# Attention of a hybrid encoder layer as one sequence of 32 head-pair steps, with separate bias tables, split copies of the output weights, and the norm rows fetched through ScalarE's queue

### What does this kernel compute?

```python
def reference(x, attn_norm_g, w_in, a_q_norm_g, ..., w1, b1, w2, b2):
    hn = rms_norm(x, attn_norm_g[i])
    proj = hn @ w_in[i]
    qa, ka, va, qb, kb, vb = jnp.split(proj, splits, axis=-1)
    out_a = windowed_sink_gqa(qa..., ka..., va..., a_sinks[i], slopes_a)   # 8 q heads, 2 kv heads, +-128 tokens, a sink logit per head
    out_b = dilated_attention(qb..., kb..., vb..., slopes_b)               # 8 heads, (window, dilation) = (128,1), (512,4), (2048,16), merged
    x = x + jnp.concatenate([out_a, out_b], axis=-1) @ w_out[i]
    hf = rms_norm(x, ffn_norm_g[i])
    x = x + moe_ffn(hf, w_router[i], b_router[i], w1[i], b1[i], w2[i], b2[i])
```

### What does the change do?

- Attention of all engines is written as one sequence of 32 pairs of units (64 units): scores, exponentials and values run across the ends of iterations with the same lead as inside them, where before each iteration ended empty.
- `q_st` and `k_st` are gone; TensorE reads `qta`, `qtb`, `kta` and `ktb` directly.
- Group B's bias tables have a place of their own (`table_b`); group A's are computed for the 384 columns in use only. GpSimd makes tables in the order A0, A0, B2, A1, A1, B2, B3, B3.
- The reciprocal of the denominators and the two normalisations of a head pair are put one, two and four units into the next head pair on VectorE.
- All negated sinks are made by one instruction in place of copies in each iteration.
- The high parts of the output weights are copied in 16 pieces of 512 columns, one after every second B unit; GpSimd makes all four low parts after its tables.
- The two rows of norm gains are fetched from ScalarE's queue at its start.
- The loops of PE and ACT over attention are unrolled in the program.

```diff
+        table_b = at("table_b", [P, 2, 2, 896], F32, r1 + 90 * KB + 16384)
-        own_sinks = at("own_sinks", [P, 4], F32, r1 + 89088)
+        own_sinks = at("own_sinks", [P, AQ], F32, r1 + 89088)
...
-        q_st = at("q_st", [P, 2, SEQ], F32, r2 + 32768)
-        k_st = at("k_st", [P, 2, SEQ], F32, r2 + 16384)
...
         def _(sp):
...
-            for n, g in enumerate((attn_norm_g, ffn_norm_g)):
-                sp.dma_start(gains_in_rows[n * ND:(n + 1) * ND, :], g.rearrange("o (k p) -> (o k) p", p=P)
-                             ).then_inc(gains_in, 16)
...
+            def bias_tables(kind, it, s):
+                cols = slice(256, 640) if kind == "a" else slice(0, 896)
+                if it % 2:
+                    pool.wait_ge(scores_read, it * 16 + 8 * s + 8)
                 for hh in range(2):
                     head = it * 4 + 2 * s + hh
+                    to = (table if kind == "a" else table_b)[:, s, hh, cols]
+                    scaled[0] += 1
+                    pool.tensor_scalar(to, dist[:, cols], nslope[:, head:head + 1], None, ALU.mult).then_inc(bias_scaled, 1)
+                    pool.wait_ge(bias_scaled, scaled[0])
+                    pool.tensor_tensor(to, to, logs[:, 0 if kind == "a" else 1, cols], ALU.add
+                                       ).then_inc(bias_ready[kind == "b"], 1)
...
+            bias_tables("a", 0, 0)
+            bias_tables("a", 0, 1)
             pool.wait_ge(qkv_done, 20)
+            bias_tables("b", 2, 0)
+            bias_tables("a", 1, 0)
+            bias_tables("a", 1, 1)
+            bias_tables("b", 2, 1)
+            bias_tables("b", 3, 0)
+            bias_tables("b", 3, 1)
+            for c in range(4):
...
+                pool.wait_ge(wout_hi_done, 4 * (c + 1))
+                pool.tensor_tensor(w_lo[:, low, :], raw[:, low, :], hi.bitcast(F32), ALU.subtract).then_inc(wout_lo_done, 1)
...
         def _(act):
+            for n, g in enumerate((attn_norm_g, ffn_norm_g)):
+                act.dma_start(gains_in_rows[n * ND:(n + 1) * ND, :], g.rearrange("o (k p) -> (o k) p", p=P)
+                              ).then_inc(gains_in, 16)
...
+            for n in range(LEAD):
+                exp_unit(*kind_of(n))
+            for n in range(4 * 16):
+                kind, it, u = kind_of(n)
+                if n + LEAD < 4 * 16:
+                    exp_unit(*kind_of(n + LEAD))
+                if u % 2 == 0:
+                    copy_unit(kind, it, u)
+                if kind == "a" and u == 8:
+                    sink_exp(it, 0)
+                if it in (1, 2) and u == 0:
+                    sink_exp(it - 1, 1)
+                if kind == "b" and u % 2 == 1:
+                    hi, loaded, _lo = wout_split(it, u // 8)
+                    piece = slice((u // 2) % 4 * 512, ((u // 2) % 4 + 1) * 512)
+                    act.wait_ge(wout_in, 16)
+                    act.activation(hi[:, piece], loaded[:, piece], ACT.Copy).then_inc(wout_hi_done, 1)
...
             dve.sem_inc(lo_done, 4)
+            for n in range(LEAD):
+                softmax_part(n)
+            for n in range(4 * 16):
+                kind, it, u = "a" if n < 32 else "b", n // 16, n % 16
+                if u % 2 == 1:
+                    copy_unit(kind, it, u)
+                if n + LEAD < 4 * 16:
+                    softmax_part(n + LEAD)
+                before_it, before_s = (it, 0) if u >= 8 else (it - 1, 1)
+                if before_it >= 0:
+                    before_kind = "a" if before_it < 2 else "b"
+                    if u % UN == 1:
+                        invert(before_kind, before_it, before_s)
+                    elif u % UN in (2, 4):
+                        normalise(before_kind, before_it, before_s, (u % UN // 2 - 1,))
+            invert("b", 3, 1)
+            normalise("b", 3, 1, (0, 1))
...
-                if u % UN == 0:
-                    pe.wait_ge(staged, (it * 2 + s + 1) if kind == "a" else (it * 4 + 2 * s - 2))
+                if u == 0 and it in (0, 2):
+                    pe.wait_ge(qkt_copied[0], 3 if kind == "a" else 7)
+                    pe.wait_ge(qkt_copied[1], 2 if kind == "a" else 6)
...
-                kt = kta[:, :] if kind == "a" else k_st[:, s, :]
+                r = it * 2 + s
+                qt = qta[:, r, :] if kind == "a" else qtb[:, r - 4, :]
+                kt = kta[:, :] if kind == "a" else ktb[:, r - 4, :]
...
+            score_pair(*pair(0))
+            score_pair(*pair(1))
+            for n in range(4 * 8):
+                kind, it, p = pair(n)
+                turn(kind, it, 2 * p)
+                turn(kind, it, 2 * p + 1)
+                if n >= 1:
+                    kind, it, p = pair(n - 1)
+                    values(kind, it, 2 * p)
+                    values(kind, it, 2 * p + 1)
+                if n + 2 < 4 * 8:
+                    score_pair(*pair(n + 2))
+            values("b", 3, 14)
+            values("b", 3, 15)
```

More of the change, by code:

```diff
@@ L249, in layer @@
         delta_ready, tables_ready = sem("delta_ready"), sem("tables_ready")
-        staged, bias_ready = sem("staged"), sem("bias_ready")
+        bias_ready = [sem("bias_a_ready"), sem("bias_b_ready")]
         scored, scores_read, exp_done = sem("scored"), sem("scores_read"), sem("exp_done")
@@ L473, in stage @@
                 for hh in range(2):
                     head = it * 4 + 2 * s + hh
[L475 to L479, removed]
@@ L481, in _ @@
-            pool.wait_ge(qkt_copied[0], 3)
-            pool.wait_ge(qkt_copied[1], 2)
+                    to = (table if kind == "a" else table_b)[:, s, hh, cols]
[4 more added lines that the diff above has]
+                                       ).then_inc(bias_ready[kind == "b"], 1)
@@ L483, in _ @@
+            scaled = [0]
             pool.wait_ge(tables_ready, 1)
             pool.wait_ge(pool_step, 3 + 2 * NP)
[L485 to L489, removed]
-            pool.wait_ge(qkv_done, 20)
[L491 to L499, removed]
+            bias_tables("a", 0, 0)
@@ new lines, in _ @@
+            bias_tables("a", 0, 1)
+            pool.wait_ge(qkv_done, 20)
+            bias_tables("b", 2, 0)
[5 more added lines that the diff above has]
+            for c in range(4):
+                it, j = 2 + c // 2, c % 2
+                low = it + 2 * j
+                hi = (wout_hi_last if j else w_lo)[:, it - 2, :]
+                pool.wait_ge(wout_hi_done, 4 * (c + 1))
+                pool.tensor_tensor(w_lo[:, low, :], raw[:, low, :], hi.bitcast(F32), ALU.subtract).then_inc(wout_lo_done, 1)
@@ L644, in sink_exp, with kind_of @@
                                ).then_inc(sink_e_ready, 1)
[L646 to L666, removed]
+            def kind_of(n):
+                return "a" if n < 32 else "b", n // 16, n % 16
+            for n in range(LEAD):
[15 more added lines that the diff above has]
+                    act.activation(hi[:, piece], loaded[:, piece], ACT.Copy).then_inc(wout_hi_done, 1)
             for t in range(NT):
@@ L899, in score_unit @@
                 if u % UN < 2:
-                    dve.wait_ge(bias_ready, it * 4 + 2 * s + hh + 1)
+                    dve.wait_ge(bias_ready[kind == "b"], (it % 2) * 4 + 2 * s + hh + 1)
                 dve.wait_ge(scored, units)
@@ L905, in score_unit @@
                                              in1=table[:, s, hh, off:off + w], scale=-1.0,
-                                             scalar=own_sinks[:, 2 * s + hh:2 * s + hh + 1], op0=ALU.add, op1=ALU.min,
+                                             scalar=own_sinks[:, it * 4 + 2 * s + hh:it * 4 + 2 * s + hh + 1], op0=ALU.add, op1=ALU.min,
                                              accum_out=neg_max[:, u:u + 1]).then_inc(scores_read, 1)
@@ L909, in score_unit @@
                     dve.tensor_tensor_reduce(out=probs[:, u % 4, 0:w], in0=bank(u % 4)[:, 0:w],
-                                             in1=table[:, s, hh, off:off + w], scale=-1.0, scalar=3e38,
+                                             in1=table_b[:, s, hh, off:off + w], scale=-1.0, scalar=3e38,
                                              op0=ALU.add, op1=ALU.min, accum_out=neg_max[:, u:u + 1]
@@ L922, in sink_gap @@
                 dve.wait_ge(scores_read, it * 16 + 8 * s + 8 + 16)
-                two = own_sinks[:, 2 * s:2 * s + 2].unsqueeze(1).to_broadcast([P, NT, 2])
+                two = own_sinks[:, it * 4 + 2 * s:it * 4 + 2 * s + 2].unsqueeze(1).to_broadcast([P, NT, 2])
                 dve.tensor_tensor(sink_d[:, 8 * s:8 * s + 8].rearrange("p (i h) -> p i h", h=2),
@@ L926, in sink_gap, with invert @@
                                   ).then_inc(sink_d_ready, 1)
-            def normalise(kind, it, s):
+            def invert(kind, it, s):
                 u8 = slice(8 * s, 8 * s + 8)
@@ L935, in normalise @@
                 dve.reciprocal(recip[:, u8], den[:, u8]).then_inc(recip_ready, 1)
+            def normalise(kind, it, s, heads):
+                u8 = slice(8 * s, 8 * s + 8)
```

(31 more changed lines are left out.)

### Where does the old version spend its time?

The page is one execution under the profiler, slowest core; times in us unless marked ns, Lnnn a source line. Parts: engine busy times, 40 slices in busy tenths (PEclk is TensorE's granted clock), DMA queues, the critical chain, the costliest instruction groups (busy, mean ns, idle before and its releaser), DMA issues.

```text
span 1537.2 us, 21381 instructions
## 1 busy us (share of the span) xinstructions
PE 1470.3 (96%) x7240; PEld 1193.3 (78%) x7240; DVE 1226.7 (80%) x1222; ACT 996.3 (65%) x828; POOL 375.7 (24%) x231
## 2 busy tenths in 40 slices
PE   5999999968999999999999999999999999999996
PEld 5887777856688888888888888888888888888885
DVE  6544554367699999999999988999999999999884
ACT  4444464144377777777777767777777777777773
POOL 1128672010022222222222222222222222222221
PEclk9999799967999999999999999999999999999998
DMA  7102002355699999999999999999999999999981
GB/s 264 55 1 110 0 1 107 123 220 200 243 372 373 373 372 376 376 372 361 368 376 373 376 378 375 363 370 377 376 375 373 365 373 367 372 366 378 381 313 22
DMA packets 89035, 450.26 MB, mean 293 GB/s; under 512 B 9024, under 2 KB 10064, under 8 KB 56240
## 3 DMA queue, kind: packets, MB, share of 16 engines
q1 hardware_dynamic: 81040, 421.85, 70.9%
q0 software_dynamic: 7392, 25.96, 7.2%
q10 hardware_dynamic: 576, 2.10, 0.3%
HBM read 433.09 MB, written 16.78 MB: 293 GB/s over the span
## 4 chain that ended last, share of the span: by engine, by line
PE 92%; DVE 4%; ACT 2%; issue 1%; DMA 0%; POOL 0%; SPq 0%; DVEq 0%; ACTq 0%; POOLq 0%
PE ps L1467 69%; PE ps L1289 6%; PE ps L1389 3%; PE ps L1342 3%; PE ps L1327 2%; PE ps L1442 1%; PE ps L1481 1%; PE ps L1449 1%; PE ps L1455 1%; PE ps L1318 1%; DVE w_lo L1138 1%; ACT probs L632 1%; PE ps L1406 1%; PE ps L1501 0%; DMA gains_in_rows<-in_ffn_norm_g 0%
## 5 line engine op out<-in xcount | busy, mean ns | idle before, releaser
L1138 DVE TENSOR_TENSOR w_lo<-w,w_hi 128x2048 fp32r<-128x2048 f32 x384 | 860.5, 2280 | 0.2
L711 ACT ACTIVATE w_hi<-w 128x2048 fp32r<-128x2048 f32 x384 | 713.8, 1907 | 99.6 <-PE ps L1467 99.6
L1467 PE MATMUL ps<-w_hi,x_hi 128*128 128x512 f32 x1024 | 292.0, 407 | 0.5 <-DVE w_lo L1138 0.5
L1467 PE MATMUL ps<-w_lo,x_hi 128*128 128x512 f32 x1024 | 277.8, 393 | 0.0
L1467 PE MATMUL ps<-w_hi,x_lo 128*128 128x512 f32 x1024 | 277.2, 393 | 0.0
L526 POOL TENSOR_TENSOR tick<-half_pow 128x1 f32<-128x1 f32 x32 | 160.6, 5017 | 446.7 <-ACT y_tok L747 446.7
L1467 PEld LDWEIGHTS ps<-w_lo,x_hi 128*128 128x128 f32 x1024 | 194.5, 190 | 42.5
L1467 PEld LDWEIGHTS ps<-w_hi,x_lo 128*128 128x128 f32 x1024 | 194.1, 190 | 42.0
L1467 PEld LDWEIGHTS ps<-w_hi,x_hi 128*128 128x128 f32 x1024 | 184.5, 191 | 47.5 <-issue 14.5
L1467 PE MATMUL ps<-w_hi,act_hi 128*128 128x512 f32 x512 | 160.9, 395 | 4.9 <-DVE act_lo L1148 4.9
L1467 PE MATMUL ps<-w_hi,act_lo 128*128 128x512 f32 x512 | 160.3, 394 | 0.0
(11 more groups left out here) (239 smaller groups left out, 1578.3 us busy)
## 6 DMA issues: line engine op xcount, KB each, us to landing
w<-in_w SPq DMA_DIRECT2D x384, 1024.0 KB, 7.6
raw<-in_w_in SPq DMA_DIRECT2D x8, 1024.0 KB, 7.3
raw<-in_w_out SPq DMA_DIRECT2D x1, 4096.0 KB, 13.7
acc<-in_x SPq DMA_DIRECT2D x4, 512.0 KB, 5.0
hf_rows<-hf ACTq DMA_DIRECT2D x4, 512.0 KB, 5.7
out<-acc SPq DMA_DIRECT2D x4, 512.0 KB, 2.6
raw<-in_w_in SPq DMA_DIRECT2D x2, 512.0 KB, 7.8
x_tok<-hf_rows,g_idx POOLq DMA_INDIRECT x34, 8.0
```

Source lines behind the costliest of these rows:

```text
L711: act.activation(w_hi[slot(i, c) % HR][:, :], ring[slot(i, c)][:, :], ACT.Copy).then_inc(hi_done, 1)
L1138: dve.tensor_tensor(w_lo_at[slot(i, c)][:, :], at_c[:, :], w_hi[slot(i, c) % HR][:, :].bitcast(F32), ALU.subtract).then_inc(lo_done, 1)
L1467: last = pe.matmul(bank(b), lhs[:, k, :], rhs[:, cols], start=(begin and j == 0 and m == 0), stop=(end and j == len(pieces) - 1 and m == 2))
```

### What were the times without the change?

| | us |
|---|---|
| median of 3 runs | 1531.15 |
| lowest, highest | 1526.55, 1532.32 |
| profiled execution, its own time | 1539.32 |
| its span in the profile | 1537.2 |

### Faster or slower?

New time over old: 0.9952, so close to no change.

| | before | after |
|---|---|---|
| median, us | 1531.33 (20 runs) | 1525.08 (20 runs) |
| lowest to highest, us | 1526.55 to 1541.22 | 1520.31 to 1533.21 |
| profiled execution, its own time | 1539.32 | 1524.96 |
| its span in the profile | 1537.2 | 1523.1 |

The ratio of the times is 0.9952, with a 95% interval of 0.9935 to 0.9968: 0.48% faster, 5 to 10 us of 1531. The forecast was 16 us and a range of 1506 to 1525 us. The two profiled executions differ by 14 us, twice what the times do. That difference between traces and times is the first thing to explain.

What follows compares the result with a forecast made beforehand. TensorE was taken to bound attention, so only its idle or slow time could be saved: 3 + 7 + 3 + 4 - 1 = 16 us, from 1531 to 1515 us, range 1506 to 1525.

Steps and rivals of the forecast that it cites:

- Start: At the kernel's start TensorE waits 3.60 us for the gain rows; from ScalarE's queue they come sooner, saving 3 us.
- The clock: In group A's attention, the 21 us at granted clock 0.55 would be 14 at full clock; at just over half a chance, 4 us.
- Group A's gaps: Gaps of 3.4 us between head pairs and 4.3 between iterations mostly go, plus one or two at the end: 7 us.
- Group B's gaps: In group B's attention, idle time is 2.0 + 2.7 us; smaller weight copies and no drain save perhaps 3 us.
- The last weight piece: Copied at the last B unit, with GpSimd subtracting after it, it may hold the output projection by a microsecond.
- The way to end slower: The clock stays low through group B too: 33 us added, less 13 saved, about 1551 us; slower given 0.03.

### Why was the prediction right or wrong?

The direction was right and the size was not: forecast were 16 us, measured about 7 (ratio 0.9952). The forecast summed 3 us at the start, 7 in group A's gaps, 3 in group B's, 4 from the clock, less 1 for the last piece of the output weights. Two of these terms failed: the clock's 4 us, which the usual execution of the kernel before did not have to give, and group A's 7 us, of which 1.3 were there.

**The main cause of the measured outcome.** The kernel is faster because TensorE idles less, at the start, where the gain rows come sooner, and in attention, where it no longer runs empty between iterations. A second trace of the kernel before and the first of the changed kernel show it side by side. TensorE is busy 1462.3 and 1462.1 us, and the span fell from 1529.9 to 1523.1 us; of the 6.6 us less idle time, 4.4 are in attention (9.5 to 5.1 us), 2.0 ahead of it (17.0 to 15.0) and 0.2 behind it.

Each part was also measured by itself. With the new attention alone, attention lasted 107.16 us instead of 111.79, at the full clock in both, and the median fell from 1531.39 to 1526.73 us. With the gain rows alone moved, attention lasted as long as before and began earlier. Over all ten traces attention begins at 131.9 to 133.9 us in the four with the gain rows on SyncE's queue and at 127.8 to 129.3 us in the six with them on ScalarE's, some 4 us apart. The timed runs of that edit alone do not show a gain (ratio 0.9994, interval 0.9969 to 1.0019), since 5 of its 12 executions took 1535 us or more.

The two gains, 4 and 4.6 us, were not fully seen in the total, because the lower clock takes a part back. In all three traces of the changed kernel attention lasted 112.95 to 112.98 us and not 107, since TensorE runs at its lower level of 1.2 GHz for 13 us of the second group A iteration (granted clock 0.50 from 158.4 to 171.5 us in the first trace). The second trace of the kernel before had no lower clock there and more of it ahead of attention, and the mean granted clock of the two executions is the same, 0.973. By stages the two traces differ by 5.6 us at the start of attention, by -1.2 in attention, by 0.6 up to the first expert product and by 1.8 from there to the last product: 6.8 us together. The 1.8 cannot be put down to the change, as that last stage took from 1187.5 to 1191.8 us in the ten traces.

Executions of like mean clock, set beside each other, agree (85 of the kernel before, 44 of the changed one). At 0.976 and above the median is 1528.5 us before (34 executions) and 1521.0 changed (14); at 0.972 to 0.974 it is 1532.3 (25) and 1525.4 (16); below that, it is 1539.7 (10) and 1529.8 (13); 16 and 1 lie between the first two groups. None of the three traces of the changed kernel is one of those 14 executions, so whether these have the stretch at the lower clock is not known.

**Start: forecast 3 us, measured about 4.** The mechanism was right: TensorE waited 3.60 us for the gain rows in the profiled execution (2.37 in the second trace), and turned them at 6.25 us rather than 9.67. The fear that the weights would take over as the limit was not borne out: the first projection product moved from 16.41 to 12.25 us. Part of the lead is the clock of the first 60 us, which differs between executions: TensorE was busy 116.3 us ahead of attention in the second trace of the kernel before and 112.7 in the changed kernel.

**The clock: forecast 4 us of gain, measured a loss of 5.8 us in attention (112.95 against 107.16 us). This is the step that failed most.** The trace showed a clock of 0.55 over 21 us of group A, and the forecast took this for what the kernel usually does. That trace's own time was 1539.32 us against a median of 1531.15, 8 us over it, and the table of times showed so; only 15 of 105 timed executions of that kernel took over 1538 us. A second trace of the same program, at 1532.10 us, had the clock at 1.00 all through attention and was 8.5 us shorter there. So in an execution near the median there was nothing to win. The size of the stretch was near: forecast were 7 us if it went, and attention in the two traces differs by 8.5.

The changed kernel in turn has the lower clock in all three traces. It comes soon behind a gap of TensorE of 1.84 us (the gap ends at 156.78 us, the clock falls at 158.4); with GpSimd's table written later the gap was 0.32 us, and in three traces of kernels so edited the clock was 1.00 all through attention, which lasted 106.7 us. That the gap sets the stretch off is possible and not shown: one trace with a gap of 1.85 us (at 161 to 163 us) had no stretch behind it, the kernel before had one behind a gap of 1.12 us in one of two traces, and the later table also left GpSimd without work for 25.7 us of group A. The times fit, less than the traces do: 1523.5 us in 16 executions without the gap, 1525.24 us in 44 with it, which is 2 us and not the 6 that attention was shorter by, and the intervals of their ratios overlap. In the two traces of the changed kernel with the later table attention began 1.2 to 1.5 us later than in the changed kernel's first two, and the way from its end to the first expert product was 1.5 to 2.2 us longer; the lower clock falls differently there too, and what makes it do so stays open.

The Trainium skill says of this clock, in the page "TensorE: Matmul & The Clock Gate", part "The HAM clock gate", that it has two levels, half and full, and that in one and the same kernel the number of products at the lower level at its start varies from run to run. These traces agree on the levels, with 0.50 and 1.00 in windows of 1 us, and they show a variation in mid-kernel as well: two traces of one program had 0.63 and 1.00 over the same 19 us.

**Group A's gaps: forecast 7 us, measured 1.3. The row was read wrongly.** The forecast took the time between the chain's leaving TensorE and its coming back, 3.4 and 4.3 us, for idle time of TensorE. The timeline shows what TensorE did there: it multiplied values and made the next scores, work that stays in any order, and was idle 1.07 us in the first and 1.30 (1.12 and 0.18) in the second. TensorE's waits for probabilities and their transposes in group A add up to 4.5 us in the kernel before (second trace) and 3.2 us in the changed kernel. What was gained at the places where it used to run empty was nearly lost again to the gap of 1.84 us, which the forecast did not have: there VectorE's small addition of the denominators took 1.68 us beside GpSimd's table, and with the table later it took 0.16 and the gap was 0.32.

**Group B's gaps: forecast 3 us, measured 3.2.** Here idle time was read from windows, length less busy time, and it was right: waits of 3.9 us before, 0.7 us after. Of the 3.9 us, 2.3 stood at the starts of the two iterations, where TensorE ran empty, and 1.6 between head pairs; what the smaller weight copies did of it was not measured apart. In all, TensorE's waits of this kind in attention fell from 8.4 us (4.5 + 3.9) to 3.9 us, by the waits of the changed kernel (waited for: us, times, longest):

```profile
PE ps L1327 <- ACT probs_t L635: 3.1, 4, 1.8
...
PE ps L1327 <- ACT probs L628: 0.8, 1, 0.8
```

**The last weight piece: forecast 1 us lost, none found.** GpSimd's last subtraction ended at 241.58 us in the changed kernel, and TensorE was turning the outputs until 244.4 us; the output projection's first product came at 244.2 us with no wait.

**The way to end slower** (the lower clock through group B, 1551 us) did not come: the clock was 1.00 from 173 us to the end of attention in all three traces.

### What carries over to other kernels?

Before a low clock in a trace is put into a sum, compare the profiled execution's own time with the median: here it was 8 us above, about what the stretch cost. Then compare traces of like mean clock, since time at the lower clock can be missing in one stage and come in another. Take idle time from the waits of the engine or from windows, not from where the chain leaves the engine, since the chain leaves it while it still does work that has to be done. And when work moves to another engine, look at what small instruction of a third now runs beside it: an addition of 8 columns that took ten times as long made the longest gap of the new attention.

### What did the runs show of the hardware?

VectorE's addition of two small tiles in SBUF (8 columns each) took 1.68, 1.68, 1.71 and 1.69 us in the four traces where it started during GpSimd's addition of two inputs of 896 columns, and in the first of them it ended as that ended (154.74 and 154.72 us); otherwise it took 0.16 or 0.17 us. With the table moved all four of its executions took 0.16 us. A reciprocal with one input, 0.20 us, ran beside a GpSimd instruction at 154.77 us and was not held. The Trainium skill states this in the page "SBUF — State Buffer", section "SBUF: two separate sides": VectorE with two inputs in SBUF and a GpSimd instruction that reads SBUF take a shared pair of ports in turn, each for its whole instruction. These runs agree.

One program had TensorE's clock at 0.63 or at 1.00 over the same 19 us of attention, and attention took 120.24 or 111.79 us, 8.5 us apart in a kernel of 1531.
